# Thirty instead of sixteen taps of one depthwise conv tile as TensorE products with diagonal blocks

**Trace summary.** How to read it: one execution, slowest core, us unless ns; L and a number is a source line. 1 busy time by engine, 2 the same in 40 slices (tenths; PEclk the granted TensorE clock), 3 DMA queues, 4 the chain that set the end, 5 groups by cost and what they waited for, 6 DMA issues and landing times.

```text
span 1742.5 us, 35738 instructions
## 1 busy us (share of the span) xinstructions
PE 1692.6 (97%) x14079; PEld 1547.7 (89%) x14079; DVE 1233.4 (71%) x3689; ACT 672.8 (39%) x1220; POOL 811.1 (47%) x683
## 2 busy tenths in 40 slices
PE   6999999999999999999999999999999999999996
PEld 2985698899999999999999999998888888888886
DVE  8989833299993999988989870166666666666654
ACT  2323443333334444444444444343333333333334
POOL 1200022345555344444343444477777777777730
PEclk8999999999999999999999999999999999999999
DMA  8555544488998698989988998689999999999981
GB/s 307 141 148 187 135 125 158 158 215 240 243 239 241 205 261 252 251 258 261 266 250 232 265 257 258 216 322 360 395 384 371 364 375 351 375 378 369 371 282 61
DMA packets 307718, 458.61 MB, mean 263 GB/s; under 512 B 27008, under 2 KB 217648, under 8 KB 305504
## 3 DMA queue, kind: packets, MB, share of 16 engines
q1 hardware_dynamic: 273648, 355.86, 65.3%
q0 software_dynamic: 33904, 100.48, 16.1%
HBM read 396.27 MB, written 127.10 MB: 300 GB/s over the span
## 4 chain that ended last, share of the span: by engine, by line
PE 94%; DVE 3%; ACT 2%; issue 1%; POOL 0%; DMA 0%; ACTq 0%; DVEq 0%
PE ps L2041 42%; PE ps L2075 28%; PE ps L1728 8%; PE ps L2014 5%; PE ps L2029 3%; PE ps L1660 1%; PE ps L1927 1%; PE ps L1982 1%; PE ps L1818 1%; PE ps L1869 0%; PE ps L1898 0%; PE ps L1688 0%; PE ps L1803 0%; PE ps L1697 0%; PE ps L1914 0%
## 5 line engine op out<-in xcount | busy, mean ns | idle before, releaser
L2041 PE MATMUL ps<-h,hl 128*128 128x256 f32 (+1 forms) x6144 | 759.5, 284 | 0.0
L2041 PEld LDWEIGHTS ps<-h,hl 128*128 128x128 f32 x6144 | 743.4, 188 | 0.1
L882 ACT ACTIVATE hl<-raw 128x512 fp32r<-128x512 f32 x512 | 322.1, 630 | 661.8 <-PE ps L2041 445.7
L653 POOL TENSOR_TENSOR hl<-raw,hl 128x512 fp32r<-128x512 f32 x260 | 363.9, 1402 | 453.9 <-ACT hl L882 453.6
L2075 PEld LDWEIGHTS ps<-WH,hl 128*128 128x128 f32 x3072 | 474.2, 188 | 40.3 <-issue 38.6
L2075 PE MATMUL ps<-WH,hl 128*128 128x336 f32 x3072 | 488.5, 318 | 1.3 <-ACT actr L915 1.3
L1592 DVE TENSOR_TENSOR hl<-raw,hl 128x512 fp32r<-128x512 f32 x252 | 175.9, 699 | 207.0 <-ACT hl L882 205.7
L1521 DVE TENSOR_SCALAR ohB<-ps,selT,gate_pieces 128x128 bf16<-128x128 bf16 x1008 | 282.5, 336 | 0.0
L661 POOL DMA_INDIRECT gathered_act<-act_spill,act_index x184 | 215.2, 1169 | 62.3 <-issue 55.6
L670 POOL DMA_INDIRECT v_rows_ring<-v_rows,v_row_index x184 | 179.1, 973 | 84.5 <-issue 48.9
L1519 DVE TENSOR_SCALAR ohA<-ps,selT 128x128 bf16<-128x128 bf16 x336 | 93.6, 278 | 34.9 <-PE ps L2029 32.8
(11 more groups left out here) (311 smaller groups left out, 1262.5 us busy)
## 6 DMA issues: line engine op xcount, KB each, us to landing
raw<-in_u SPq DMA_DIRECT2D x128, 512.0 KB, 6.9
v_rows<-in_v SPq DMA_DIRECT2D x128, 512.0 KB, 6.2
raw<-in_v SPq DMA_DIRECT2D x128, 512.0 KB, 7.4
act_spill<-actr SPq DMA_DIRECT2D x128, 260.0 KB, 3.5
raw<-in_w_ada SPq DMA_DIRECT2D x64, 512.0 KB, 3.8
gate_spill<-stage SPq DMA_DIRECT2D x21, 1024.0 KB, 8.1
hring<-act_spill SPq DMA_DIRECT2D x128, 168.0 KB, 5.6
gbp<-gate_spill SPq DMA_DIRECT2D x16, 1344.0 KB, 8.2
```

The costliest lines, as they stand in the source:

```text
L653: pool.tensor_tensor(hl[:, n % 2, 1, c], raw[:, n % NRAW, c], hl[:, n % 2, 0, c].bitcast(F32), ALU.subtract).then_inc(s_wlo, 1)
L882: act.activation(hl[:, n % 2, 0, c], raw[:, n % NRAW, c], ACT.Copy).then_inc(s_whi, 1)
L2041: last = pe.matmul(ps[:, 2 * (m % 2) + h, 0:b - a], hl[:, m % 2, w, q * P:(q + 1) * P], h2[:, r, q, a:b], start=q == 0 and (w, r) == (0, 0 ...
```

**Old kernel.**

- median of 3 runs: 1746.84 us (1746.49 to 1746.88)
- the profiled execution: 1744.35 us
- its span, first to last instruction: 1742.5 us
- granted TensorE clock over the span: 0.991
- TensorE matmul busy: 1692.6 us, 97% of the span
- VectorE busy: 1233.4 us, 71%
- ScalarE busy: 672.8 us, 39%
- GpSimd busy: 811.1 us, 47%

**Computes.**

```
h   = modulate(rms_norm(x, norm1_g), sh1, sc1)
z   = h @ w_in                      # -> a | gate | u, 512 channels each
hc  = a * sigmoid(gate)
hc  = causal_depthwise_conv(hc, conv_buf, conv_w, conv_b)   # width 31: 31 taps and a bias per channel
hc  = silu(layer_norm(hc, conv_ln_g, conv_ln_b))            # mean and variance over the 512 channels
hs  = s5_mixer(u, ...)              # state space scan, y, z = gelu(y), z * sigmoid(z @ w_glu)
x   = x + g1 * (concat[hc, hs] @ w_out)
x   = x + g2 * peer_ffn(...)        # 16384 experts, the long part of the kernel
y   = modulate(rms_norm(x, final_norm_g), shift, scale)
```

**Modification.** The number of taps of tile 2 that TensorE does goes from 16 to 30. Everything else follows from this constant: L1914 runs over `w` up to 29, the diagonal blocks become 30 times 32 columns, and VectorE keeps tap 0 of tile 2 alone.

```
--- before.py
+++ after.py
@@ -72,7 +72,7 @@
 AFTER_SCAN = 37
 CP = CT - 1
 CH = 2
-PT = 16
+PT = 30
 CQ = 32
 VR0 = 4
 VG = 2
```

**Estimate beforehand.** The prediction took TensorE to bound the kernel (94% of the chain): 0 for VectorE's relief + 3.45 us for 56 matmuls + 0 given back, on the median 1746.84 us, gave 1750.3 us, range 1747.0 to 1753.2 us.

**Outcome.** New time over old: 1.003, so close to no change.

The changed kernel takes 1750.62 us (median of 7 runs, 1749.88 to 1755.07), the kernel before 1746.49 us beside it (7 runs, 1743.8 to 1747.2). The ratio is 1.003 with a 95% interval of [1.002, 1.004]: slower by 4.1 us of medians. The forecast was 1750.3 us, 3.45 us slower, and the time lies in its range.

The account below looks back on a forecast made before the run.

Parts of the forecast that it names:

- TensorE bounds the stage, and VectorE's taps are worth nothing on the path: Stage 183 to 212 us: TensorE has no idle time; VectorE's 8.8 us less work is worth 0; rival's chance 0.06.
- the predicted end of the taps (about 190): VectorE's last tap in the changed kernel at about 190 us, then idle 5 to 6 us before the first L1312.
- ScalarE, GpSimd, SyncE and the later stages give nothing back: Other engines and later waits: no new wait, nothing returned, taken as 0; rival that added time is absorbed, chance 0.09.
- rows 8: Profile rows of TensorE's waits from 212 to 300 us for ScalarE, VectorE and GpSimd, summing to 6.7 us.
- Fifty-six matmuls at 61.5 ns are 3.45 us: TensorE's tile 2 taps: added matmuls at the steady rate, ends of the stretch paid once, cost 3.45 us.
- Sixty are not a whole number of bursts (8 matmuls make 16 records), 64 and 120 are: Reason given for taking 3.45 us over the 4.04 us from tile 3's stretch of 60 matmuls.
- The reading that I put aside: Tile 3's 60 matmuls at 72.2 ns each, by which 56 are 4.04 us; dearer rival, including a clock fall, chance 0.10.
- The upper bound of the term: Upper end for the 56 added matmuls on TensorE, 4.04 us; the lower end was 2.8 us.
- the lower reading: 56 added matmuls cost 3.45 us and not 3.85 us, which by the tiling-mode rule counts the drain twice.
- 4.62 us for 7 packs: Cost of the 112 added records at 660 ns a pack if packs did not overlap; not used in the sum.
- the border of 3.49: About 0.2%, 3.49 us, what a measurement can tell from no change; slower had chance 0.47, no change 0.46.

Follow-up runs that it names:

- the nine counts: Kernels with 12, 16, 17, 21, 25, 27, 28, 29 and 30 taps of tile 2 on TensorE; stretches from 3.34 us (12) to 8.49 us (30).
- Half the columns: Changed kernel's 30 taps with 256 moving columns in place of 512, half the positions left out; stretch 5.07 us, 3.42 us less.
- the version with 12 taps: Against the kernel before: 12 taps on TensorE, VectorE pre-adding conv tiles so column sums run over two tiles; 1744.3 us, ratio 0.999 [0.9982, 0.9999].
- VectorE's side alone: Against the kernel before: VectorE does one tap of tile 2, TensorE keeps 16, 14 left out; stretch 4.40 us, stage 21.72 us, both as before.

**Why the prediction was right, and where its size was off.**

*TensorE bounds the stage, and VectorE's taps are worth nothing on the path.* Right, and shown by both halves of the change apart: with 16 taps on TensorE the stage is 21.72 us whether VectorE has 47 taps or 33, and with 30 it is 25.8 us whether VectorE has 47 or 33. The relief went where it was said to go, into waits; the predicted end of the taps (about 190) and the 5 to 6 us of idle time are the measured 190.12 and 5.97.

*ScalarE, GpSimd, SyncE and the later stages give nothing back.* Right: rows 8 come again to the digit. ScalarE's wait for the GLU product is again 0.34 us, in the same place.

*Fifty-six matmuls at 61.5 ns are 3.45 us.* This is the term that was mis-sized; it measured 4.09 us. The pace itself was good: 29 taps, 52 matmuls more than before, cost 7.64 - 4.40 = 3.24 us, 62.3 ns each. What failed is the step "Sixty are not a whole number of bursts (8 matmuls make 16 records), 64 and 120 are", by which the ends would be the same for 16 and for 30 taps. Behind the last record they are, 0.52 us in both. Ahead of it they are not. The pattern has a period of about 34 records and not of 16, 128 records end in a burst and 240 end behind a pause, and the 30th tap alone costs 0.85 us. The reading that I put aside, tile 3's 60 matmuls at 72.2 ns, gave 4.04 us and was the nearer one, though not for its reason, since no single price per matmul holds for the nine counts. The upper bound of the term, 4.04 us, was 0.05 us too low. That the forecast time was met to 0.3 us (1750.3 against 1750.62) is in part luck: the term was 0.64 us too small, and the median of before that it was added to was 0.35 us above the one measured beside the changed kernel.

*The rules weighed.* The Trainium skill's "TensorEngine Tiling (Array Packing)", Key Properties, has a drain at a change of tiling mode, on which the lower reading was leaned. The traces agree in so far as the time from the last record to the next work is the same 0.52 us for every count of taps; no run shows how much of it is the drain. That the ends as a whole are alike is not so, since the last records ahead of it start late by different times. The 660 ns for a pack of 16 in the Trainium skill's "TensorE: Matmul & The Clock Gate", Measured speedup vs the span model, gave 4.62 us for 7 packs. The prediction took 16 records as a pack there. But the 16 places are filled by 16 matmuls, which leave 32 records, so 56 matmuls are 3.5 packs, and by the same figure an estimate of 2.31 us. Measured were 4.09 us, and for 52 matmuls (3.25 packs) 3.24 us, 1.00 us for each pack of 16 matmuls. Neither count gives the measured time.

*The chances.* With 3.45 us just under the border of 3.49, slower and no change had nearly the same chance. The measured 4.1 us lies above it, though the lower end of the interval (1.002) touches it.

What stays open is why the records pause every 34 or so, and why the last records of some stretches start later than in a longer one. Weight loads run ahead of products (232 against 218 begun at 6.8 us in the rows above). Half the columns take 40% off and leave the pauses at the same record numbers, so the pauses go by the number of instructions, and what lies between them goes at least in part by the columns. No run here shows the cause.

**What to carry to other kernels.**

Before work is taken from a busy engine, look in the timeline for the one without idle brackets in that stage: it was TensorE here, and moving taps onto it cost their full price while VectorE's 9 us bought only waits; the gain lay in moving TensorE's column sums the other way. A stretch of many small overlapping matmuls has no price per matmul: the same tap cost 0.07 or 0.85 us according to where the stretch ended, so try the counts around the one wanted. For changes of a few us, compare distances within one trace, from a point ahead of the change to one behind it; within the stage these agreed to 0.01 us where whole runs differed by several.

**What the runs showed of the hardware that was not expected.**

In the expert part TensorE idles once for 2.9 us, waiting for VectorE's one-hots. What the clock does behind this idle time differs between executions. Before, the timeline and the clock of a stretch around it:

```profile
571.45 0.83 PE L2029 MATMUL ps<-ohB,ohA 128*128 128x128 bf16 x12 [2.91 <-DVE ohB L1521]
```

```profile
568.00:574.00 6.00, 3.09 (x33) 1.00 0.26 91
574.00:580.00 6.00, 6.00 (x58) 1.00 0.71 211
```

and the changed kernel:

```profile
575.61 1.42 PE L2029 MATMUL ps<-ohB,ohA 128*128 128x128 bf16 x12 [2.90 <-DVE ohB L1521]
```

```profile
572.00:578.00 6.00, 3.10 (x24) 0.81 0.24 90
578.00:584.00 6.00, 6.00 (x54) 0.91 0.53 153
```

With the same idle time the granted clock stayed at 1.00 (2.4 GHz) in the one and fell towards the lower level (1.2 GHz) for some us in the other, where the same 12 matmuls took 1.42 us in place of 0.83. The first to the last start of L2041 is 804.8 or 804.9 us in the three traces without this drop (before, 29 taps, the version with 12 taps) and 806.1 to 807.5 us in the other ten, the changed kernel among them: 1.3 to 2.7 us more. The kernel of VectorE's side alone has the drop and the kernel before has not, though TensorE does the same instructions in both, so more taps on TensorE are not needed for it. With one trace of each kernel it can't be told whether an edit makes the drop more frequent. It is as large as the effects studied here, and of the 5.5 us between the two profiled spans it is 1.6.
